# Hybrid DiT with PEER: tile-by-tile pipeline with streamed weights and column-tiled v sums

## The diff under test

The program becomes one list of slots that all engines follow (`plan`). Tiles go in a fixed order, context first. Only the first tile of each layer is mixed with no picks beside it; each pick of tile n hosts one of the 83 steps of the mixer of tile n + 1. Weights no longer stay in SBUF: they come in chunks of 512 KB through a ring of five (`load`), once per tile (merge, output and query weights), per pair of tiles (projections) or per group (convolution). Modulated inputs, queries and convolution results go through DRAM. A v gather now takes 4 tokens x 32 picks on its 128 partitions, and its product has 32 output columns, so that four such products stand beside each other in TensorE's columns; the diagonals of ScalarE give way to a masked spread on VectorE, once per two heads. Gathers of v follow those of u by 36 picks instead of 16; v has 6 buffers instead of 8. The dot product reads the token from SBUF instead of PSUM.

```diff
-UR, VR = 6, 8
+PAIR = 2 * TOPK
+UR, VR = 6, 6
+NS = 5
+LEAD = 3
 LAG = 2
-LEAD = 3
...
+
+ORDER = [(0, 4), (0, 5), (0, 0), (0, 1), (0, 2), (0, 3), (1, 0), (1, 1), (1, 2), (1, 3)]
...
+    def hosted(n):
+        at = {}
+        if n + 1 < FIRST[ORDER[n][0]] + COUNT[ORDER[n][0]]:
+            for s in range(83):
+                at[s] = [("mix", n + 1, s)]
+            at[83] = [("turn", n + 1)]
+        if n == 0:
+            steps = ([("proj", 1, st) for st in range(18)] + [("proj", 2, st) for st in range(18)]
+                     + [("conv", 1, st) for st in range(16)] + [("row", 8)])
+            for i, step in enumerate(steps):
+                at.setdefault(87 + i // 2, []).append(step)
...
+        elif n == 5:
+            for e in range(MODS):
+                at.setdefault(4 + 3 * e, []).append(("mod", MODS + e, 0))
+                at.setdefault(6 + 3 * e, []).append(("mod", MODS + e, 1))
+            for r in range(12, 17):
+                at.setdefault(44 + 2 * (r - 12), []).append(("row", r))
+            for i, st in enumerate((0, 1, 2, 3, 4, 5, 6, 7, 8, 9, 10)):
+                at.setdefault(56 + i, []).append(("proj", 3, st))
+            for st in range(18):
+                at.setdefault(70 + 2 * st, []).append(("proj", 4, st))
+        elif n == 6:
...
+    for l in range(LAYERS):
+        for S in range(P * COUNT[l] + BEHIND + 8):
+            n = FIRST[l] + S // P
+            at = hosted(n) if S % P == 0 and S // P < COUNT[l] else at if S % P else {}
+            out.append(((l, S), at.get(S % P, [])))
+        if l == 0:
+            out += [(None, [("proj", 5, st)]) for st in range(18)]
+            out += [(None, [("conv", 2, st)]) for st in range(16)]
+            begin(6, {})
+    return out
...
+            def load(src):
+                c = ring[0]
+                ring[0] += 1
+                w.wait_ge("w_used", c - NS + 1)
+                sp.dma_start(wring[:, c % NS, :], src).then_inc(w_in[c % NS], 16)
...
-            def gather_v(i, k):
...
                 pool.sem_inc(s["pool_turn"], 1)
-                at = i % PH * TOPK + k
...
                 nc.gpsimd.indirect_dma_start(
-                    vr[:, row % VR, :], None, v_rows, bass.IndirectOffsetOnAxis(ap=idx[:, at:at + 1], axis=0)
+                    vr[:, row % VR, :], None, v_rows, bass.IndirectOffsetOnAxis(ap=idxT[:, pair % 3, i:i + 1], axis=0)
...
-                            gather_v(i0 + i - 1, k)
+                r0, n = P * FIRST[l], P * COUNT[l]
+                for S in range(n + BEHIND):
+                    if S < n:
+                        gather_u(r0 + S)
+                    if S >= BEHIND:
+                        gather_v(r0 + S - BEHIND)
...
+                    for part in CHUNKS_AT[off]:
+                        src = chunk().rearrange("p (a b) -> p a b", b=BW)
...
+                            if part < 4:
+                                k = 2 * part + a
+                                x_ = mm(bank(b), xTt[:, k, :], src[:, a, :], k == 0, k == KD - 1)
...
-            def sums(i, lo, hi):
...
-                    mm(bank(0), dg[:, k, :], vr[:, row % VR, 0:BW], opens, True)
-                    mm(bank(1), dg[:, k, :], vr[:, row % VR, BW:D], opens, True).then_inc(s["v_used"], 1)
...
+            def two_sums(row):
+
+                pair = row // PAIR
...
+                for r in (row, row + 1):
+                    pe.wait_ge(v_in[r % VR], 16 * (r // VR + 1))
+                for half in range(2):
+                    for r in (row, row + 1):
+                        at = r % PAIR
+                        g, i8 = at % 4, at // 4
+                        opens = r % P < 4
+                        m = mm(bank(half)[32 * g:32 * g + 32, :], spread[:, pair % 2, 8 * g + i8, :],
+                               vr[:, r % VR, half * BW:(half + 1) * BW], opens, True)
+                        if half:
+                            m.then_inc(s["v_used"], 1)
...
-            def diagonals(i):
...
-                    nc.scalar.activation(dg[:, k, :], ident[:], ACT.Copy, scale=coef[:, k:k + 1]
-                                         ).then_inc(s["diag_done"], 1)
...
-            h_cur = ps[:, 2 * BW:4 * BW]
...
-                v.tensor_tensor_reduce(u, u, h_cur, 1.0, 0.0, ALU.mult, ALU.add,
...
+                v.tensor_tensor_reduce(u, u, hn[:], 1.0, 0.0, ALU.mult, ALU.add,
...
+            def spread_pair(pair):
...
+                o = spread[:, pair % 2].rearrange("p i n -> p (i n)").rearrange("p (i n) -> p i n", n=32)
+                for g in range(4):
+                    x_ = v.tensor_tensor(o[:, 8 * g:8 * g + 8, :], over(c4[:, 8 * g:8 * g + 8], 32), pick_mask[:], ALU.mult)
+                    if g < 3:
+                        ch.inc(x_)
+                x_.then_inc(s["spread_done"], 1)
...
+            for at, steps in PLAN:
+                if at:
+                    peer(*at)
```

More of the change, by code:

```diff
@@ new lines, in chunk_counts @@
+def chunk_counts(steps):
+    used, n = {}, 0
+    for at, beside in steps:
+        if at:
+            l, S = at
+            i, k = divmod(S, TOPK)
+            j = PH * FIRST[l] + i
+            if k in (8, 9) and i + LEAD < PH * COUNT[l]:
+                n += 1
+                used["q", j + LEAD, k - 8] = n
+        for d in beside:
+            if d[0] == "mod" and d[2] == 0:
+                n += 4
+            elif d[0] == "proj" and (2 <= d[2] < 6 or PAIRS[d[1]][3] and (6 <= d[2] < 10 or 11 <= d[2] < 15)):
+                n += 1
+            elif d[0] == "conv" and d[2] % 4 < 3:
+                n += 1
+            elif d[0] == "mix" and 41 <= d[2] < 71:
+                n += len(CHUNKS_AT[(d[2] - 41) % 5])
+            elif d[0] == "mix" and 72 <= d[2] < 76:
+                n += 2
+            elif d[0] == "lead" and d[3] == 0:
+                n += 2
+                used["q", PH * FIRST[d[1]] + d[2], 1] = n
+            used[d] = n
+    return used
@@ L108, in hybrid_dit_peer @@
         csig = sb("csig", [P, KD, 2])
[L109 to L116, removed]
+        csilu = sb("csilu", [P, KD, 32])
+        bias_t = sb("bias_t", [P, LAYERS, 48])
+        mod_t = sb("mod_t", [P, LAYERS, 48, 2])
+        ln_t = sb("ln_t", [P, 4 * LAYERS, KD])
@@ L117, in hybrid_dit_peer @@
+        msb = sb("msb", [P, 2, P])
+        kss = sb("kss", [P, 2, KV])
+        qss = sb("qss", [P, 2, HEADS])
+        mx = sb("mx", [P, 2, 2, 2])
+        nm = sb("nm", [P, 2, 2])
+        sums = sb("sums", [P, 2, 3, 2])
+        total = sb("total", [P, 2, 2])
+        rec = sb("rec", [P, 2, 2])
         stats = sb("stats", [P, 2, 6])
         mv = sb("mv", [P, 2])
[L119 to L134, removed]
@@ L181, in hybrid_dit_peer @@
[L181 to L195, removed]
+        sd_m = sb("sd_m", [P, 3])
@@ L196, in hybrid_dit_peer @@
+        sd_e = sb("sd_e", [P, 3])
+        q_sb = sb("q_sb", [P, 2, P])
+        qT_sb = sb("qT_sb", [P, 2, P])
+        sc = [sb(f"sc{b}", [P, 2, P]) for b in range(2)]
+        work = sb("work", [P, 2, TOPK * TOPK])
+        cand = work[:, 0, :].rearrange("p (a b) -> p a b", b=TOPK)
+        cand2 = work[:, 1, :].rearrange("p (a b) -> p a b", b=TOPK)
+        sc2 = work[:, 1, :].rearrange("p (a b) -> p a b", b=P)
+        eq = work[:].rearrange("p t (a b) -> p (t a) b", b=TOPK)
         gates = sb("gates", [P, PH * TOPK])
@@ L209, in hybrid_dit_peer, with region @@
         idx = sb("idx", [P, PH * TOPK], U32)
+        idxf = sb("idxf", [P, 2, PAIR])
+        idxT = sb("idxT", [P, 3, PAIR], U32)
         dots = sb("dots", [P, 2, TOPK])
         gl = sb("gl", [P, TOPK])
-        coef = sb("coef", [P, TOPK])
+        coef = sb("coef", [P, 2, PAIR])
+        AK = 28
+        arena = sb("arena", [P, AK * 256])
+        def region(kb, *shape):
+            n = 1
+            for v in shape:
+                n *= v
+            a0 = int(kb * 256)
+            assert a0 + n <= AK * 256, (kb, shape)
+            v = arena[:, a0:a0 + n]
+            if len(shape) == 2:
+                return v.rearrange("p (a b) -> p a b", b=shape[1])
+            if len(shape) == 3:
+                return v.rearrange("p (a b c) -> p a b c", b=shape[1], c=shape[2])
+            return v
+        xTg = region(0, KD, LAT * P)
+        rt = region(16, BW)
+        rq = region(18, 2, BW)
+        rk = region(22, 2, 2 * P)
+        stage = region(24, 2, BW)
+        xbs = region(16, BW)
+        zb = region(18, BW + 4)
+        ycv = region(22, BW)
+        ybs = region(24, BW)
+        qTt = region(0, 2, BC, P)
+        xTt = region(4, KD, P)
+        ybt = region(8, BC, P)
+        ysb = region(10, 2, P)
+        yT = region(11, 2, BC, P)
+        pr = region(15, 2, TILES * P)
+        pts = region(21, 2, TILES, P)
+        sg = region(15, BW)
+        mtmp = region(17, BW)
+        mrow = region(19, D)
+        mT = region(23, KD, P)
         ps = stack.enter_context(nc.psum_tensor("ps", [P, 8 * BW], F32))
@@ L280, in hybrid_dit_peer, with keys_of @@
-        MOD_HEADS = 5
```

(233 more changed lines are left out.)

1937 lines of the change are left out of this document (919 added, 1018 removed).

## The program it belongs to

```python
q = (xb @ w_pq).reshape(PEER_BLOCK, PEER_HEADS, 2, half)
s = jnp.einsum('thpd,hpnd->thpn', q, sub_keys).astype(jnp.float32)
...
top, pos = lax.top_k(cand, PEER_TOPK)
expert = jnp.take_along_axis(cand_idx, pos, axis=-1)
g = jax.nn.softmax(top, axis=-1).astype(xb.dtype)
u = jnp.take(u_tab, expert, axis=0)
v = jnp.take(v_tab, expert, axis=0)
a = jax.nn.gelu(jnp.einsum('td,thkd->thk', xb, u), approximate=False) * g
return jnp.einsum('thk,thkd->td', a, v)
```

## Baseline

| what | before |
|---|---|
| median time | 5336.59 us |
| the profiled execution's span | 5334.1 us |
| TensorE matmul busy | 4580.5 us (86%) |
| VectorE busy | 2976.1 us (56%) |
| ScalarE busy | 1065.3 us (20%) |
| GpSimd busy | 2427.7 us (46%) |
| moved by DMA | 1506.39 MB, mean 282 GB/s |
| first and last start of a u gather | 1172.7 and 5282.6 us |

### Profiler output for the unedited kernel

How to read it: one execution, slowest core, us unless ns; L and a number is a source line. 1 busy time by engine, 2 the same in 40 slices (tenths; PEclk the granted TensorE clock), 3 DMA queues, 4 the chain that set the end, 5 groups by cost and what they waited for, 6 DMA issues and landing times.

```text
span 5334.1 us, 50012 instructions
## 1 busy us (share of the span) xinstructions
PE 4580.5 (86%) x14880; PEld 2248.8 (42%) x14880; DVE 2976.1 (56%) x7190; ACT 1065.3 (20%) x2651; POOL 2427.7 (46%) x2576
## 2 busy tenths in 40 slices
PE   4999899978888888888888778899986888888887
PEld 2466655533333333333333333555443333333333
DVE  1554411167676776767766634552137677676764
ACT  0123300012222222222222111231002222222221
POOL 0000000017777777777776540000006777777775
PEclk7999799989999999999999988999998999999999
DMA  7000011339999999999999991000249999999998
GB/s 292 0 20 28 0 42 52 115 115 413 419 416 418 419 408 420 408 415 419 418 419 421 420 392 43 16 31 31 76 160 366 419 413 416 419 411 419 415 419 350
DMA packets 391232, 1506.39 MB, mean 282 GB/s; under 512 B 44408, under 2 KB 45048, under 8 KB 386936
## 3 DMA queue, kind: packets, MB, share of 16 engines
q0 software_dynamic: 368640, 1342.34, 62.0%
q1 hardware_dynamic: 22392, 161.72, 8.0%
HBM read 1501.69 MB, written 2.20 MB: 282 GB/s over the span
## 4 chain that ended last, share of the span: by engine, by line
PE 37%; issue 20%; DMA 20%; POOL 16%; DVE 7%; ACT 1%; SPq 0%; POOLq 0%; DVEq 0%; ACTq 0%
PE ps L480 34%; DMA arena<-in_u_tab,idx 17%; POOL arena L449 8%; POOL arena L459 8%; DVE arena L1310 3%; DMA arena<-in_v_tab,idx 2%; PE ps L587 2%; DMA arena<-in_w_mod 1%; DMA arena<-in_w_qkv 0%; ACT arena L785 0%; DVE arena L1132 0%; DVE mx L1118 0%; DMA mods<-arena 0%; PE ps L512 0%; DVE arena L1243 0%
## 5 line engine op out<-in xcount | busy, mean ns | idle before, releaser
L480 PE MATMUL ps<-arena 128*128 128x512 f32 (+7 forms) x12032 | 4373.1, 520 | 613.8 <-DMA arena<-in_v_tab,idx 416.2
L480 PEld LDWEIGHTS ps<-arena 128*128 128x128 f32 (+1 forms) x12032 | 2059.4, 196 | 2843.1 <-issue 1635.2
L449 POOL DMA_INDIRECT arena<-in_u_tab,idx x1280 | 1212.1, 947 | 2437.2 <-DVE idx L1387 1985.2
L1310 DVE CUSTOM_DVE_ANT_0 arena<-arena,ps 128x1024 f32<-128x1024 f32 x1280 | 1562.6, 1221 | 997.7 <-DMA arena<-in_u_tab,idx 996.3
L459 POOL DMA_INDIRECT arena<-in_v_tab,idx x1280 | 1212.2, 947 | 445.4 <-issue 363.0
L785 ACT COPY arena<-ps 128x256 f32<-128x256 f32 (+3 forms) x518 | 219.4, 429 | 1611.8 <-PE ps L480 881.6
L921 ACT ACTIVATE arena<-ident,coef 128x128 f32<-128x128 f32 x1280 | 382.5, 387 | 375.9 <-DVE coef L1317 375.9
L1236 DVE TENSOR_TENSOR arena<-arena,ps 128x768 f32<-128x768 f32 (+1 forms) x32 | 26.3, 822 | 370.3 <-PE ps L480 370.3
L941 ACT ACTIVATE gl<-dots 128x16 f32<-128x16 f32 x80 | 17.3, 216 | 1003.6 <-DVE dots L1310 1003.6
L1132 DVE COPY arena<-ps 128x384 f32<-128x384 f32 (+1 forms) x128 | 79.9, 624 | 216.3 <-PE ps L587 211.6
L853 ACT ACTIVATE arena<-ps,nm 128x768 f32<-128x768 f32 (+2 forms) x160 | 123.6, 772 | 289.7 <-DVE nm L1122 162.3
(11 more groups left out here) (111 smaller groups left out, 1627.0 us busy)
## 6 DMA issues: line engine op xcount, KB each, us to landing
arena<-in_w_mod SPq DMA_DIRECT2D x24, 2048.0 KB, 11.0
arena<-in_w_gb SPq DMA_DIRECT2D x48, 768.0 KB, 4.2
arena<-in_u_tab,idx POOLq DMA_INDIRECT x1280, 8.2
arena<-in_v_tab,idx POOLq DMA_INDIRECT x1280, 8.2
arena<-in_w_qkv SPq DMA_DIRECT2D x2, 6144.0 KB, 22.2
arena<-in_w_conv SPq DMA_DIRECT2D x24, 512.0 KB, 3.6
arena<-mods SPq DMA_DIRECT2D x21, 512.0 KB, 6.7
arena<-in_w_out SPq DMA_DIRECT2D x2, 4096.0 KB, 13.4
```

The costliest lines, as they stand in the source:

```text
L449: nc.gpsimd.indirect_dma_start(ur[:, row % UR, :], None, u_rows, bass.IndirectOffsetOnAxis(ap=idx[:, at:at + 1], axis=0)).then_inc(u_in[ro ...
L480: return nc.tensor.matmul(o, lhsT, rhs, start=first, stop=last, skip_group_check=True)
L1310: v.tensor_tensor_reduce(u, u, h_cur, 1.0, 0.0, ALU.mult, ALU.add, dots[:, i % 2, k:k + 1]).then_inc(s["dots_done"], 1)
```

## Timing with the edit

Change in run time: -2.9%.

The kernel after takes 5178.95 us (median of four runs, 5177.72 to 5180.12), the kernel before 5334.71 us in the same session: a ratio of 0.971, 95% interval 0.9698 to 0.9721, 156 us faster.

What follows compares the result with a forecast made beforehand. The prediction took DMA to bound the picks: 4050 us there, openings of 410 and 390, 60 for lead-in and drain, 25 last norm and 120 waits, about 5055 us. It predicted 5050 us, range 4800 to 5380.

Steps and rivals of the forecast that it cites:

- The bound: Under the picks, DMA was taken to be the limit, as in the kernel before: 415 GB/s at a full DMA share.
- The traffic: Whole kernel: 1342 MB of gathers, 417 MB of weight chunks and 25 MB of spills and small loads, 1784 MB in sum.
- The openings: Uncovered stretches ahead of each layer's picks: 410 us for the first with its modulation, an estimated 390 us for the second.
- the rate under the picks: All bytes at 415 GB/s: 4300 us, less 250 us for the 103 MB in the openings, so 4050 us under picks.
- 120 us for every wait: Allowance of 120 us for waits between engines that now go in lockstep by slot.
- lead-in, drain, last norm and waits: Added terms: 60 us for lead-in and drain of the two gather streams, 25 us last norm, 120 us waits between engines.
- the 5055 us of the sum: Whole kernel: 4050 us under picks, openings of 410 and 390, then 60, 25 and 120 us; about 5055 us together.
- TensorE's room: Under the gathers, TensorE (84% busy in the kernel before) has room for mixer work if the v products overlap.
- the halving of the v sums: On TensorE, two rows issued together should halve the sums; 1536 four-column-tile products of 334 ns stood at 62.8 us busy.
- The way to slower that was named: Dot products reading two SBUF operands hold up GpSimd's gathers: 5850 us; slower, with partial hold-up or slot stalls, given 0.16.
- The forecast of 1970 ns for every gather: If held up, each of 2560 gathers takes 1970 ns: GpSimd alone needs 5040 us, the kernel 5850 us with the openings.
- The longest gather of the kernel before: Its 1970 ns against a median of 937 may show that dot products with two SBUF operands hold up gathers.

## Afterwards

### Why the prediction was right in direction and too low by 129 us

The main cause of the measured outcome is the overlap of the next tile's mixer with the gathers. With the mixer steps taken out of the picks' slots and run as blocks, and nothing else changed, the kernel took 6256 us instead of 5179 us. The overlap is worth 1077 us; all the rest of the change (a mixer run tile by tile, weights loaded again for every tile, column tiles, projections hosted beside picks) costs 921 us net, and 156 us are left.

- The bound was named rightly: DMA binds under the picks. Without the weight chunks of the eight hosted mixers (185 MB) the kernel took 4921 us, 258 us less. At 397 GB/s these bytes cost 465 us. The rest did not come back: in the merge of a hosted mixer TensorE was then busy in all of 51 us.
- The traffic was right: 1784 MB forecast, 1797 MB moved.
- The openings, ahead of each layer's first dot product, were forecast at 410 and 390 us, together 800. Measured: 351 us to the first dot product, and 474 us between the layers, of which the first 62 us are the drain of the layer's v sums, which the forecast held elsewhere. That makes 351 and 412, together 763 us, 37 us less.
- The step that failed is the rate under the picks: 415 GB/s for all bytes, taken from a stretch with almost nothing but gathers, and 120 us for every wait. With lead-in, drain, last norm and waits the forecast gave the picks 4255 us. They took 2665 + 62 + 1609 + 77 = 4413 us, 158 us more; less the 37 us above, that is the 121 us between the 5055 us of the sum and the profiled 5176 us.
- What stands in place of the 415: 1631 MB moved in the 4274 us of the two picks' stages, 382 GB/s. A tile with a hosted mixer ran at 397 GB/s, one without at 404. Worst was the end of the first tile, which also hosts projections and convolution: 233 us at 242 GB/s, with TensorE busy for 201 us and DMA for 0.71 of the time. At 415 GB/s its 56 MB take 136 us, so 97 us were lost there. The forecast priced that work by its bytes, and TensorE was the limit. The first tile of the second layer lost another 71 us (427 us at 346 GB/s), some of it the start of the two gather streams, which the forecast priced apart.
- TensorE's room was right, and so was the halving of the v sums, but only at the same clock. The forecast took it from products whose lengths add up to more than their busy time, which plain pipelined products show too (768 transposes of 287 ns stood at 119.7 us busy). The run with the two rows of a pair in one column group shows it: four v products took 3.62 us there and 1.91 us side by side, both at a granted clock of 1.00. In total they held TensorE 2389 us instead of 1526 us, and the kernel took 5316 us, 137 us more. So without products side by side nearly all of the gain is gone. The Trainium skill ("TensorEngine Tiling (Array Packing)", When to Use Tiling) says that a left operand of 32 columns allows four column tiles. The kernel issues products for two of them at a time, and the trace shows a factor of 1.9 for these at the same clock.
- The way to slower that was named, gathers held up by dot products with two SBUF operands, is there, at a small price. With a dot product of one operand the kernel took 5146 us, 33 us less, its gathers 943 to 950 ns instead of 1081 to 1088. The forecast of 1970 ns for every gather in that case was far off: only a gather that starts under a dot product waits for its end, and the median stayed at 940 ns. The longest gather of the kernel before, 1970 ns, which the forecast took as a possible sign, was none: with a dot product of one operand that kernel has one of 1987 ns. In the kernel before, the same operand alone cost 2.4% (5477 us). Why it costs less in the kernel after is not shown.

What stays open: why a hosted tile runs at 397 GB/s with a DMA share of 1.01, where the kernel before moved 415 to 417 at 1.02. The second operand is at most a small part of it (398 to 401 GB/s without it), and the mix with weight loads is not all of it: the last tile, with 133 MB of gathers and 3 MB of weights, ran at 404 GB/s, and at 407 without the second operand. Whether the v gathers' new order of rows, their six buffers instead of eight or their distance of 36 picks slows the packets was not tried. The times with the mixer apart and with the weight loads left out rest on one run each; their differences of 1077 and 258 us are far above the spread of the others.

### What to carry to other kernels

When work is moved under a stage that is bound by DMA, price it twice: by its bytes, and by the engine that does it, slot by slot, since a dense spell of products empties the queues even where the average has room (here 233 us at a DMA share of 0.71, with TensorE busy 201 of them). A pipeline by tiles also has its price: here the overlap was worth 1077 us, and 921 us of it went back into the rest of the rebuilding, the weights loaded again for each tile among it. Leave some per cent on a rate taken from another kernel: 415 GB/s before were 397 to 404 GB/s after, even where nearly all the bytes were the same gathers. And when runs are compared tile by tile, cut each at its own first and last dot product.

### What the runs showed of the hardware

- A VectorE operand moved from PSUM to SBUF lengthened GpSimd's gathers from 947 ns to 993 (u) and 1058 ns (v) on average, and cost 2.4% of the kernel before, though GpSimd was idle a quarter of the stretch and VectorE's own instruction kept its length (1222 and 1225 ns at the median). The control with one SBUF operand and no PSUM operand had gathers of 943 and 948 ns. The Trainium skill ("SBUF — State Buffer", the section on the two separate sides) says that such an instruction and a GpSimd instruction that reads SBUF shut each other out for the whole of it. One way round the trace agrees: in the kernel after, 588 of the 610 gathers that started with more than 0.3 us of a dot product left ended 0.80 to 0.83 us after its end. The other way round it does not show a wait for the whole of a gather: 703 dot products started with more than 0.4 us of a gather left, and the longest of them took 1255 ns.
- A full DMA share is no full rate: 415 GB/s at 1.02 in the kernel before, 398 at 1.01 in the same kernel with the SBUF operand, 397 at 1.01 in a hosted tile of the kernel after, since the share counts the time of packets, and packets took longer (3458 us for all gathers instead of 3307 us).
- TensorE's granted clock was 0.99 on average in a tile of the kernel before (busy 277 of 320 us), 0.89 with a hosted mixer (317 of 418), 0.79 in the tile without one (196 of 337), and 1.00, the upper of its two levels (2.4 GHz), in the 51 us without weight loads in which it never paused. The busy share alone does not tell it: a mixer run as a block had 0.71 with 164 of 221 us busy, nearly the share of the hosted tile. The same four v products took 1.91 us at 1.00 and 3.63 us at 0.50, the lower level, after a wait of 11 us for DMA. So busy time at one clock does not compare with busy time at another: the v products saved 863 us in total, though at the same clock each pair took 53% of its time.
